# Moving the issue of 128 key-page copies from GpSimd's queue to SyncE's queue, in the projection stage of a hybrid decoder kernel

### Which function is being tuned?

```python
h = rmsnorm(x, norm_w[0])                 # 2048 prompt rows + 32 sample rows (padded to 17 tiles of 128)
pr = h @ w_in_ab                          # 1024 -> 3140 columns: part 0 is 0:1092, part 1 is 1092:3140
...
# dsa_sample: keys and values of the past, through the page table (8 batches x 16 pages of 128 rows)
phys_page = take(page_table, lp // PAGE_SIZE)
kp = cache_k.reshape(-1, 2, 64)[phys_page * PAGE_SIZE + lp % PAGE_SIZE]
vp = cache_v.reshape(-1, 2, 64)[phys_page * PAGE_SIZE + lp % PAGE_SIZE]
ik_past = cache_kidx[page_table]
```

### What does the change do?

The loop that issues key pages is called by SP instead of POOL. SP issues eight key pages at each position 0 to 15 of `ORDER`, right behind the store of that position and ahead of the next position's `rows`. POOL keeps only its memset and the `rstd` of each tile, and no longer waits for the page table. The keys count on a semaphore of the stage, `key_kept`, which is cleared with the others and so starts at 1.

```diff
-        eighths = [(b, first) for b in range(DB) for first in (0, 8)]
...
         def key_pages(eng, b, first):
...
-                       .then_inc(S["late_values"], 16)
+                       .then_inc(S["key_kept"], 16)
...
             sp.wait_ge(S["ptab0_loaded"], after(16))
+            eighths = [(b, first) for b in range(DB) for first in (0, 8)]
             for n, (t, part) in enumerate(ORDER):
                 if part == 0 and 3 <= t + 2 <= NT:
                     rows(t + 2)
                 if n < len(eighths):
                     index_pages(sp, *eighths[n])
                 store(t, part)
+                if n < len(eighths):
+                    key_pages(sp, *eighths[n])
                 if part == 0 and t >= EARLY:
                     sp.wait_ge(S["hT_sb"], after(2 * t + 2))
                     sp.dma_start(io["hT_all"][t * P:(t + 1) * P, :],
                                  hT[:, t % (LAG + 2), :, :].rearrange("p c t -> p (c t)"))\
                       .then_inc(S["hT_stored%d" % (t % 2)], 16)
             sp.wait_ge(S["idx_kept"], after(16 * DB * NPG))
-            sp.wait_ge(S["late_values"], 16 * DB * NPG)
+            sp.wait_ge(S["key_kept"], after(16 * DB * NPG))
...
             pool.wait_ge(S["n0_ready"], after(1))
-            pool.wait_ge(S["ptab0_loaded"], after(16))
             for t in range(NT + 1):
...
-                if t < len(eighths):
-                    key_pages(pool, *eighths[t])
```

More of the change, by code:

```diff
@@ L1197 @@
 PROJECT_SIGNALS = """
-    c0_loaded hT_sb hT_stored0 hT_stored1 idx_kept m_evac m_ps n0_ready pr_stored00 pr_stored01 pr_stored10
-    pr_stored11 ptab0_loaded rstd0_ready ss0_ready value_kept w0_loaded0 w0_loaded1 w0_loaded2 w0_loaded3
-    w0_loaded4 w0_loaded5 w0_loaded6 x0_loaded0 x0_loaded1 x0_loaded2 x0_scaled xT_ps"""
+    c0_loaded hT_sb hT_stored0 hT_stored1 idx_kept key_kept m_evac m_ps n0_ready pr_stored00 pr_stored01
+    pr_stored10 pr_stored11 ptab0_loaded rstd0_ready ss0_ready value_kept w0_loaded0 w0_loaded1 w0_loaded2
+    w0_loaded3 w0_loaded4 w0_loaded5 w0_loaded6 x0_loaded0 x0_loaded1 x0_loaded2 x0_scaled xT_ps"""
 LAYER0_SIGNALS = """
```

### Where does the old version spend its time?

How to read it: one execution, slowest core, us unless ns; L and a number is a source line. 1 busy time by engine, 2 the same in 40 slices (tenths; PEclk the granted TensorE clock), 3 DMA queues, 4 the chain that set the end, 5 groups by cost and what they waited for, 6 DMA issues and landing times. The chain is left out here.

```text
span 4267.8 us, 47903 instructions
## 1 busy us (share of the span) xinstructions
PE 3495.6 (82%) x15465; PEld 2026.5 (47%) x15465; DVE 1880.5 (44%) x3884; ACT 1390.1 (33%) x2831; POOL 860.0 (20%) x1709
## 2 busy tenths in 40 slices
PE   7999548899898988866538978979989864997998
PEld 4445334455555555653214434434434444665665
DVE  0000056677777775326400331521502436674664
ACT  2111135566565756522101111111111113442442
POOL 3112253221121100000000000000000004775572
PEclk9999778999999996877768989989989886998999
DMA  7333225454333320024041011010110113322321
GB/s 238 103 107 121 89 88 163 146 156 128 113 118 104 107 63 3 3 83 168 0 175 55 29 50 49 27 61 34 33 58 32 46 38 111 103 85 86 127 75 60
DMA packets 239806, 366.62 MB, mean 86 GB/s; under 512 B 54628, under 2 KB 139661, under 8 KB 235437
## 3 DMA queue, kind: packets, MB, share of 16 engines
q1 hardware_dynamic: 215920, 334.62, 24.2%
q10 hardware_dynamic: 19584, 21.05, 1.4%
q0 software_dynamic: 4096, 8.40, 0.7%
HBM read 279.22 MB, written 106.04 MB: 90 GB/s over the span
## 5 line engine op out<-in xcount | busy, mean ns | idle before, releaser
L1898 PE MATMUL QB<-hT,w_c 128*128 128x512 f32 (+1 forms) x1280 | 480.0, 529 | 0.0
L328 PE MATMUL P0A<-w_all,hT 128*128 128x512 f32 (+1 forms) x1200 | 432.9, 522 | 0.0
L631 PE MATMUL PB<-wb,hT_ahead 128*128 128x512 f32 x704 | 367.1, 648 | 3.4 <-ACT prb L751 1.9
L655 PEld LDWEIGHTS PO<-vst,ptT 128*128 128x128 f32 x2176 | 294.8, 207 | 81.0 <-issue 43.1
L1898 PEld LDWEIGHTS QB<-hT,w_c 128*128 128x128 f32 x1280 | 220.3, 191 | 218.1 <-issue 218.1
L655 PE MATMUL PO<-vst,ptT 128*128 128x64 f32 x2176 | 308.3, 287 | 13.4 <-ACT ptT L771 13.1
L328 PEld LDWEIGHTS P0A<-w_all,hT 128*128 128x128 f32 x1200 | 207.9, 191 | 220.5 <-issue 220.5
L2148 POOL TENSOR_SCALAR stat<-stat 128x1 f32<-128x1 f32 x17 | 3.3, 191 | 1438.6 <-POOLq L120 1438.6
L1864 PE MATMUL QS<-w_o,yT 128*128 128x512 f32 x544 | 277.3, 674 | 11.5 <-ACT yT L1996 11.5
L642 PE MATMUL PT<-ident,sm 128*128 128x128 f32 x1088 | 198.2, 308 | 106.1 <-ACT sm L763 105.9
L1887 PE MATMUL QA<-w_c,hT 128*128 128x512 f32 (+1 forms) x816 | 274.6, 493 | 9.3 <-ACT hT L2011 9.3
(11 more groups left out here) (404 smaller groups left out, 5253.0 us busy)
## 6 DMA issues: line engine op xcount, KB each, us to landing
wb<-in_w_in_ab SPq DMA_DIRECT2D x176, 512.0 KB, 3.7
out_c_all<-crow SPq DMA_DIRECT2D x272, 64.0 KB, 1.7
w_c<-in_w_in_c ACTq DMA_DIRECT2D x8, 1544.0 KB, 17.8
w_all<-in_w_in_ab SPq DMA_DIRECT2D x48, 256.0 KB, 8.0
out_pr_all<-pr_out SPq DMA_DIRECT2D x17, 546.0 KB, 2.9
pra<-out_pr_all SPq DMA_DIRECT2D x16, 546.0 KB, 4.6
x_rows<-in_x_all SPq DMA_DIRECT2D x17, 512.0 KB, 6.0
yab<-out_yab_all SPq DMA_DIRECT2D x17, 512.0 KB, 3.8
```

The source lines that it names most:

```text
L328: ins = pe.matmul(PA[u % 6][:, 0:b - a], hT[:, t % (LAG + 2), c, :], w_all[:, c, a:b], start=(c == 0), stop=(c == KD - 1))
L631: ins = pe.matmul(PB[:, :], hT[:, 2 * q + k, :], wb[:, u % 4, k, :], start=(q == 0 and k == 0), stop=(q == 3 and k == 1))
L655: ins = pe.matmul(PO[:, h * HD:(h + 1) * HD], ptT[:, v % 2, k * P:(k + 1) * P], vst[:, 4 * c + k, a * HD:(a + 1) * HD], start=(c == 0 and ...
L1898: ins = pe.matmul(PB[b % 2][:, 0:N], w_c[:, c, b * P:(b + 1) * P], hT[:, c, 0:N], start=(c == 0), stop=(c == KD - 1))
```

### How fast was the old version?

| | |
|---|---|
| median of 3 runs | 4269.43 us |
| range of the 3 runs | 4258.62 to 4272.51 us |
| the profiled execution's own time | 4269.43 us |
| its span in the profile | 4267.8 us |
| PE busy over the span | 3495.6 us, 82% |
| DVE / ACT / POOL busy | 44% / 33% / 20% |
| mean granted TensorE clock | 0.88 of full speed |
| end of the projection stage's last PSUM copy | about 471 us after the start |

### Faster or slower?

New time over old: 1.0283, so slower.

| | before | changed |
|---|---|---|
| median | 4264.02 us (4 runs) | 4383.06 us (4 runs) |
| range | 4258.57 to 4272.51 | 4379.88 to 4391.48 |
| ratio to before, 95% interval | | 1.0283 [1.0255, 1.0311] |
| span of the profiled execution | 4267.8 us | 4379.1 us |
| last copy of the projection stage ends | 470.79 us | 576.16 us |

By the medians the change costs 119.0 us. In the two profiles the span grows by 111.3 us (the profiled execution of the kernel before, 4269.43 us, lies 5.4 us above the median in this table), and 105.4 us of that are a longer projection stage. Four more executions of the changed kernel, the profiled one among them, took 4371.09 to 4395.66 us, so single executions spread more than the range in the table.

The account below looks back on a forecast made before the run. PE was taken to bound the projection stage, with SP's in-order queue nearly as full. Tile 12 113.6 us later plus 3.0 us of restart gave +116.6 us, so 4269.43 us becomes 4386 us, range 4345 to 4440.

Parts of the forecast that it names:

- What bounds the stage, and which queue is late: Projection stage: PE sets the pace; SP's in-order queue becomes too long without waits, so x tiles go out late.
- The price of a call: Eight key pages on SP cost the index loop's 11.87 us, 13.2 with entry and exit; sixteen calls 211 us.
- dearer and cheaper key pages: Rivals on key pages' cost on SP: dearer, +85 us, 4471 us, chance 0.13; cheaper, -30 us, 4356 us, chance 0.10.
- The sum up to tile 12's x: SP's times added without waits until it issues tile 12's x: 478.6 us against 357.99 before.
- From x to the end: After tile 12's x: 8.1 us from issue to scaled, 3.0 us at PE's last restart, then the stage as before.
- the restart: PE's slower transposes and first products after standing idle before tile 12: 3.0 us added.
- POOL's early start: Tile 1's rstd about 9.5 us earlier, PE's first products up to 9.3 us earlier; costed at nothing.
- What ends PE's waits: From 65 us on, PE's idle stretches end with ACT's scaling, and ACT's waits with the DMA of x.
- the new semaphore is two more instructions on SP: nothing: The added semaphore's instructions in SP's stream were costed at nothing.
- Nothing behind it can win back the loss: After the projection stage's barrier, the later stages keep their lengths, so the stage's loss stays in the total.
- Hidden anyway: Rival: SP's 193.1 us of waits nearly hold the calls' 211 us; 4269 us, at most +17; chance 0.03.
- faster: Rival: POOL's early rstd lets PE start 9.3 us earlier and keep the lead; 4260 us, chance 0.02.

Follow-up runs that it names:

- half doses: Changed kernel with eight of sixteen key calls on SP, the others on POOL: SP at positions 0 to 7, 4305.49 us; at 8 to 15, 4305.13 us.
- slope of 15.9 us per us of a call: From the changed kernel with SP's key-page loop written out: stage 31.1 us shorter, 1.96 us less per call; 4341.38 us, ratio 1.0175.
- spare-time kernel: Changed kernel with thirteen key calls on SP at part-1 positions and positions 16 to 22, three on ACT: 4263.37 us, ratio 0.9998 to before.
- spare-time kernel with earlier x: Changed kernel with thirteen key calls in SP's and three in ACT's spare time, each x tile issued one part-0 position earlier: 4255.37 us, ratio 0.9976.

### Why was the prediction right, and where not?

The forecast was 4386 us, the range 4345 to 4440; measured 4383.06. The mechanism in the stage was right, but that the total is within 3 us is luck. The stage grew 11.2 us less than forecast; the median of the kernel before came out 5.4 us below the 4269.43 us that the forecast starts from; and what lies outside the stage, put at nothing, is 13.6 us (119.0 less 105.4).

- **What bounds the stage, and which queue is late:** as predicted. SP has no waits left at the page positions, the stores are ready when it reaches them, and x goes out late. The half doses, the slope of 15.9 us per us of a call and the spare-time kernel show it.
- **The price of a call:** right. A mean of 12.07 us against 11.87; the second run per row, with twice the bytes, adds 40 ns per issue (578 against 538), not 660. The rivals of dearer and cheaper key pages are out.
- **The sum up to tile 12's x:** mis-sized by 9.1 us (469.52 against 478.6). The weights' issue ended 2.2 us earlier, the sixteen index calls took 184.7 instead of 189.9, the key calls 193.1 instead of 189.9, and the entries, exits and stores together 4.9 us less; I had taken the loop's entry behind x at 1.65 us and it is 1.07 (62.02 to 63.09).
- **From x to the end:** x issued to PE 7.1 us instead of 8.1, the restart 1.9 us instead of 3.0. The slow restart is there: behind 29.07 us of idle, 1.97 us for eight transposes as in the earlier trace rows, 16.66 instead of 15.63 for the tile. Together with the sum: +105.4 instead of +116.6 us for the stage.
- **POOL's early start:** costed at nothing, and that is what it gave here. It is worth 9.5 us once nothing else takes it away, as the spare-time kernel with earlier x shows.
- **What ends PE's waits:** I had named ACT's scaling throughout. That holds for tiles 3, 4, 5 and 12; for the x of tiles 8 to 11 it is ACT's copies (34.4 us in four waits). The time came out the same, since both wait for one x load, but I had read ACT's order in the code and not followed it to the PSUM buffers.
- **The step that failed:** "the new semaphore is two more instructions on SP: nothing" and "Nothing behind it can win back the loss", with which I held every later stage fixed. I had not asked what it does to the later stages that the code of sixteen calls moves into SP's stream. Where that stream lies does reach them: with one more instruction the changed kernel loses 16.9 us less (4368.27 against 4385.13), and then the change costs 101 us (4368.27 against 4267.28). That is less than the 105 us of the stage, as the samples stage is shorter too.
- **Hidden anyway, faster:** neither happened. The pages' transfers were hidden indeed, and their landing was even shorter (2.3 us median against 2.6 on POOL), but nobody waits for either. A page takes 1.5 us of SP's queue beside a median of 2.3 us from issue to landing, and 128 times 1.5 us are 192 us. Of SP's 193.1 us of waits, by the prediction's sum, only about 89 lay among the page positions.

### What carries over to other kernels?

A queue that only issues DMAs is an engine: add up its time per step, register reads and loop entries included, and compare it with the step of the engine that bounds the stage. Spare time of such a queue counts only where it lies; the same 128 pages cost 105 us of the stage behind the stores of the first sixteen positions and nothing in the steps of SP and ACT that had room. When a load is late, look at what stands behind it in the same queue before giving the load a way of its own; and before believing a difference of some 0.3% between two programs, shift the code by an instruction.

### What did the runs show of the hardware that I had not expected?

- Where instructions lie is worth some 17 us of 4385 (0.4%) by the medians: one instruction more on SP took away 14 instruction packets of 8.2 KB, 4.2 to 4.7 us at each of three jumps of a loop, and 10 to 14 us of a stage that the edit does not touch.
- A DMA of 128 rows with two runs of 256 bytes each is issued from SP in 578 ns and one with one run each in 538 ns: from one run to two, and from 32 to 64 KB, adds 40 ns.
- The same eight pages in a hardware loop on SP take 12.07 us and written out, with constant page positions, 10.44 us: 1.6 us less per eight pages.
- With nothing changed in them, the mixers and the last stage differ by 6 and 10 us between two profiles of one kernel, the fourth stage by 0.2 us.
